# x loaded once and cast on chip, another order in the last attention's rows, and other norms in the last token tile

## The diff under test

The first load of x becomes eight float loads by SyncE's queue, cast chunk by chunk by ScalarE (even) and VectorE (odd); the first panel comes in two halves, and the later second load of x for tile 0 is gone. Norms square the mean on ScalarE from PSUM, and the ones are 1/1024, so that the product gives means. The last two norms of tile 3 (`bare`) subtract the mean straight from PSUM and leave the shift out. In tile 3 the rows of the attention have another order, the scores come in all pieces but the last and then the last, and the evictions of some units come after the exponentials. A small logarithm (PL) stands ahead of the output products and after the last up product. The norms spread in the fill of tiles 1 and 2 go at every fourth unit instead of every second.

```diff
+def bare(t, li):
+
+    return t == 3 and li > 0
...
-    return [(k, min(256, n - k), k // 256, 0 if k < 1024 else 1) for k in range(0, n, 256)]
+    last = 512 * (len(row_pieces(t, s)) - 1)
+    return [(k, min(256, n - k), k // 256, 0 if k < last else 1) for k in range(0, n, 256)]
...
-def score_halves(t, s):
+def score_parts(t, s):
+
     n = len(row_pieces(t, s))
-    return range(0, min(2, n)), range(2, n)
+    return (range(0, n), range(0)) if n <= 2 else (range(0, n - 1), range(n - 1, n))
...
-    return out + with_norm(mixed(convs[12:], ups(t + 1, 1)), t - 1, 2, 2, 2) + downs(t + 1, 1)
+    return out + with_norm(mixed(convs[12:], ups(t + 1, 1)), t - 1, 2, 2, 4) + downs(t + 1, 1)
...
+        if t == 3:
+            out += A + (turned(p, 0) if p else []) + (product(pp) if pp else []) + [("EX",) + row + (0,), ("EX",) + row + (1,)]
+            out += [("E" if kept_back(u) else "EV",) + u for u in A] + B + (turned(p, 1) if p else []) + (back(pp) if pp else []) + C
+            pp, p = p, row
+            continue
...
+def kept_back(u):
+
+    return u[0] == "D" or (u[0] == "C" and u[3] == 1)
...
+            out += [("PL",)]
...
-    out += with_norm([("D", 2, 2, n, part) for n in range(8 - HELD, 8) for part in range(2)], 3, 1, 2, 0)
-    out += with_norm([x for x in stage_ffn(3, 2)], 2, 2, 4, 2)
+    held = [("D", 2, 2, n, part) for n in range(8 - HELD, 8) for part in range(2)]
+    out += with_norm(held, 3, 1, 2, 0, False) + [("E",) + u for u in held]
+    units = stage_ffn(3, 2)
+    last = []
+    for i, x in enumerate(units):
+        last += [x] + ([("LF", 3, 1, (i - 3) // 2)] if 3 <= i < 19 and i % 2 else []) + ([("PL",)] if i == 2 * NJ - 1 else [])
+    out += with_norm(last, 2, 2, 32, 2)
...
+TAKEN = {x[1:] for x in PLAN if x[0] == "E"}
+TAKEN_V = {x[1:] for x in PLAN if x[0] in ("E", "EV")}
...
-                    b, before = any_bank(("LM", t, li, m), ("lnd", t, li, "mean" if m == 0 else "var"))
+                    b, before = any_bank(("LM", t, li, m), (("xc", t, li, 7) if bare(t, li) else ("lnd", t, li, "nmr")) if m == 0 else ("lnd", t, li, "var"))
...
-                for p in score_halves(t, s)[half]:
+                for p in score_parts(t, s)[half]:
...
-                    e.wait_ge(*at("expp", t, h, s, max(i for i, x in enumerate(row_exps(t, s)) if x[3] == half)))
+                    e.wait_ge(*at("expp", t, h, s, exp_of(t, s, chunks[-1] // 4)))
...
+                a1, a2 = accs(t, li)
+                e.wait_ge(*at("mm", "LM", t, li, 0))
+                e.activation(out=a1, in_=pbk[bank_of["LM", t, li, 0]][:, :], func=AF.Square).then_inc(*sig("msq", t, li))
...
+            for c in range(0, 8, 2):
+                e.wait_ge(*at("xq%d" % c))
+                e.copy(out=xb[0][:, c, :], in_=xf[:, c * T:(c + 1) * T]).then_inc(*sig("xca", c))
...
+                elif kind == "PL":
+                    e.activation(out=epst[:, 1:2], in_=epst[:, 0:1], func=AF.Ln).then_inc(*sig("lntab"))
...
-                    e.wait_ge(*(at("xfl", t) if w == 1 else at("xfn", t, 1, n)))
+                    e.wait_ge(*((at("xfl", t) if t > 0 else at("xq%d" % n)) if w == 1 else at("xfn", t, 1, n)))
...
-                if n > 0 and not (split and n == 8 - HELD):
+                if n > 0 and not (split and n == 8 - HELD) and not (bare(t, li) and n == 7):
                     add_square(t, li, n - 1)
-                if n == 7 or (split and n == 7 - HELD):
+                if n == 7 or (split and n == 7 - HELD) or (bare(t, li) and n == 6):
...
+            def centre(t, li, c):
+                x = xfc(t, li, c)
+                e.tensor_tensor(out=x, in0=x, in1=pbk[bank_of["LM", t, li, 0]][:, :], op=ALU.subtract).then_inc(*sig("xc", t, li, c))
...
+                e.wait_ge(*at("msq", t, li))
+                if bare(t, li):
+                    e.wait_ge(*at("mm", "LM", t, li, 0))
+                    centre(t, li, 0)
+                    centre(t, li, 1)
                 e.wait_ge(*at("mm", "LM", t, li, 1))
-                e.tensor_tensor(out=a2, in0=a1, in1=a1, op=ALU.mult).then_inc(*sig("lnd", t, li, "msq"))
-                e.wait_ge(*at("lnd", t, li, "msq"))
-                e.scalar_tensor_tensor(out=a2, in0=pbk[bank_of["LM", t, li, 1]][:, :], scalar=1.0 / D, in1=a2,
-                                       op0=ALU.mult, op1=ALU.subtract).then_inc(*sig("lnd", t, li, "var"))
+                e.tensor_tensor(out=a2, in0=pbk[bank_of["LM", t, li, 1]][:, :], in1=a1,
+                                op=ALU.subtract).then_inc(*sig("lnd", t, li, "var"))
+                if bare(t, li):
+                    centre(t, li, 2)
+                    centre(t, li, 3)
...
             def norm_shift(t, li):
+                if bare(t, li):
+                    return
                 a1, a2 = accs(t, li)
                 e.wait_ge(*at("rstd", t, li, 1))
-                e.scalar_tensor_tensor(out=a1, in0=a1, scalar=-1.0, in1=a2, op0=ALU.mult,
+                e.scalar_tensor_tensor(out=a1, in0=pbk[bank_of["LM", t, li, 0]][:, :], scalar=-1.0, in1=a2, op0=ALU.mult,
...
+                    if c > 3:
+                        centre(t, li, c)
+                    e.wait_ge(*at("xc", t, li, c))
+                    if c == 0:
+                        e.wait_ge(*at("rstd", t, li, 1))
+                    e.tensor_tensor(out=x, in0=x, in1=a2, op=ALU.mult).then_inc(*sig("xhat", t, li, c, 1))
+                    return
...
-                    e.wait_ge(*at("mm", "S", t, h, s, 1))
-                    e.tensor_reduce(out=bm[i][:, 0:4], in_=scores_at(t, h, s, 0, 1024).rearrange("p (a b) -> p a b", b=256),
+                    e.wait_ge(*at("mm", "S", t, h, s, last - 1))
+                    e.tensor_reduce(out=bm[i][:, 0:2 * last], in_=scores_at(t, h, s, 0, 512 * last).rearrange("p (a b) -> p a b", b=256),
                                     axis=AX.X, op=ALU.max).then_inc(*sig("bmax", t, h, s, 0))
...
-            for q in range(4):
-                if q == 0:
-                    feed(0)
-                e.dma_start(out=xb[0][:, 2 * q:2 * q + 2, :], in_=xTv[:, 2 * q:2 * q + 2, 0:T]).then_inc(*landed("xbq%d" % q))
-            e.memset(onesf[:], 1.0).then_inc(*sig("setup", "ones"))
+            first = wpk[0:128 * 2048].rearrange("(p f) -> p f", p=128)
+            e.dma_start(out=ring[0][:, 0:1024], in_=first[:, 0:1024]).then_inc(*landed("slot0", 0, "front"))
+            e.wait_ge(*at("slot0", 0, "front"))
+            e.dma_start(out=ring[0][:, 1024:2048], in_=first[:, 1024:2048]).then_inc(*landed("slot0", 0))
+            e.memset(onesf[:], 1.0 / D).then_inc(*sig("setup", "ones"))
...
+                e.dma_start(out=xf[:, c * T:(c + 1) * T], in_=xTv[:, c, 0:T]).then_inc(*landed("xq%d" % c))
...
-            e.wait_ge(*at("mm", "U", 0, 1, 4, 1))
-            load_x(0)
```

More of the change, by code:

```diff
@@ L384, in at @@
         return self.handle[name], self.known[(name,) + key]
-SIGNALS = ["mm", "silu", "gh", "hid", "resid", "sq", "acc", "lnd", "rstd", "xhat", "xbn", "xfn", "kt", "ks", "km", "qv",
+SIGNALS = ["mm", "silu", "gh", "hid", "resid", "sq", "acc", "lnd", "xc", "msq", "rstd", "xhat", "xbn", "xfn", "kt", "ks", "km", "qv",
            "vva", "vvd", "gsel", "bmax", "negm", "bias", "expp", "psc", "ta", "td", "rec", "dv", "ao", "cvh", "halo_in", "ub",
-           "halo_out", "tapa", "tap", "co", "sga", "gy", "mrg", "setup", "cons", "xfl", "vecl", "identl", "tril", "pastl"] + \
-          ["xbl%d" % t for t in range(1, NT)] + ["xbq%d" % q for q in range(4)] + ["slot%d" % i for i in range(NSLOT)] + \
+           "halo_out", "tapa", "tap", "co", "sga", "gy", "mrg", "setup", "cons", "lntab", "xca", "xcd", "xfl", "vecl", "identl", "tril", "pastl"] + \
+          ["xbl%d" % t for t in range(1, NT)] + ["xq%d" % c for c in range(8)] + ["slot%d" % i for i in range(NSLOT)] + \
           ["spw%d" % c for c in range(8)] + ["rl%d" % c for c in range(8)] + ["st%d" % c for c in range(8)]
@@ L528, in weight @@
                 gi = PANEL_NO[panel_key(unit, i)]
-                if here["panel"] != gi:
+                if gi == 0 and unit == ("U", 0, 1, 0, 0):
+                    if i == 0:
+                        e.wait_ge(*at("slot0", 0, "front"))
+                elif here["panel"] != gi:
                     e.wait_ge(*at("slot%d" % (gi % NSLOT), gi))
@@ L564, in first @@
                         def first(k):
-                            if k % 2 == 0:
-                                e.wait_ge(*at("xbq%d" % (k // 2)))
+                            e.wait_ge(*at("xca" if k % 2 == 0 else "xcd", k))
                     elif w == 1:
@@ L803, in norm_scale @@
             def norm_scale(t, li):
-                _, a2 = accs(t, li)
+                a1, a2 = accs(t, li)
+                e.wait_ge(*at("mm", "LM", t, li, 0))
+                e.activation(out=a1, in_=pbk[bank_of["LM", t, li, 0]][:, :], func=AF.Square).then_inc(*sig("msq", t, li))
                 e.wait_ge(*at("lnd", t, li, "var"))
@@ L900, in _ @@
             for x in PLAN:
+                if x in TAKEN:
```

(22 more changed lines are left out.)

## The computation

```python
for l in range(DEPTH):                       # DEPTH = 1, D_MODEL = 1024, D_FF = 2816, 8 heads of 128
    x = layer_norm(ALPHA * x + 0.5 * swiglu(x, ffn1_w_up[l], ffn1_w_down[l]), ln1_g[l], ln1_b[l])
    mix = hybrid_mixer(x, w_in[l], ...)      # block-sparse causal attention and a short convolution, gated
    x = layer_norm(ALPHA * x + mix, ln2_g[l], ln2_b[l])
    x = layer_norm(ALPHA * x + 0.5 * swiglu(x, ffn2_w_up[l], ffn2_w_down[l]), ln3_g[l], ln3_b[l])
```

## Where the time went without the edit

| | us |
|---|---|
| median of 3 runs | 1866.1 |
| lowest and highest | 1864.11 and 1922.83 |
| the profiled execution: its own time | 1864.06 |
| its span on the core shown (cores 1858.1 to 1862.5) | 1862.5 |
| busy: TensorE, VectorE, ScalarE, GpSimd | 1766.0, 1075.4, 721.0, 240.8 |
| idle of TensorE, 0 to 90 us | 30.4 |
| idle of TensorE, 1350 to 1550 us (last attention) | 19.1 |
| mean granted TensorE clock of each core | 0.985 to 0.986 |

### Its profile

One profiled execution on the slowest core, in us unless ns is written; L12 is line 12 of the kernel. 1 busy time (PEld: TensorE's weight loads), 2 busy tenths in 40 slices (PEclk: granted clock), 3 DMA queues, 4 the chain that ended last, 5 costly groups with the idle time before them and its releaser, 6 DMA issues.

```text
span 1862.5 us, 30857 instructions; the slowest of 8 cores (1858.1 to 1862.5 us)
## 1 busy us (share of the span) xinstructions
PE 1766.0 (95%) x9712; PEld 877.4 (47%) x9712; DVE 1075.4 (58%) x2007; ACT 721.0 (39%) x1553; POOL 240.8 (13%) x459
## 2 busy tenths in 40 slices
PE   6899999999999999999999989999989899898995
PEld 2344544445544444444655534544455555543442
DVE  1125456557555675556766667655767676537425
ACT  1114333344422332253544354434455555514312
POOL 2111111111111111111111101111100000011110
PEclk9999999999999999999999999999999999999997
DMA  9999999999999899999889979999965555798892
GB/s 149 182 168 158 189 174 140 155 200 161 141 137 152 145 179 170 148 201 164 129 128 138 147 121 170 140 153 186 160 103 81 80 86 86 129 148 142 150 169 66
DMA packets 86427, 271.12 MB, mean 146 GB/s; under 512 B 9344, under 2 KB 13440, under 8 KB 86272
## 3 DMA queue, kind: packets, MB, share of 16 engines
q0 software_dynamic: 68000, 235.50, 83.0%
q1 hardware_dynamic: 18272, 33.64, 5.9%
HBM read 487.80 MB, written 16.78 MB: 271 GB/s over the span
## 4 chain that ended last, share of the span: by engine, by line
PE 79%; DVE 10%; issue 5%; ACT 4%; DMA 2%; DVEq 0%; POOL 0%; ACTq 0%; POOLq 0%
PE scr L542 35%; PE pb L542 33%; PE pb L674 3%; PE scr L622 2%; DMA ring<-wpk 2%; PE pb L701 2%; PE scr L656 1%; ACT P L846 1%; PE pb L622 1%; DVE bm L1069 1%; DVE bm L1075 1%; PE pb L696 1%; PE scr L658 1%; DMA xb<-xT 1%; PE scr L595 1%
## 5 line engine op out<-in xcount | busy, mean ns | idle before, releaser
L542 PE MATMUL pb<-xb,ring 128*128 128x512 bf16 x2480 | 580.4, 382 | 5.6 <-DVE tb L936 3.2
L542 PE MATMUL scr<-xb,ring 128*128 128x512 bf16 x2192 | 508.6, 383 | 31.8 <-DMA xb<-xT 14.2
L1199 POOL DMA_DIRECT2D ring<-wpk x441 | 233.6, 531 | 1570.2 <-PE scr L542 621.3
L542 PEld LDWEIGHTS pb<-xb,ring 128*128 128x128 bf16 x2480 | 236.9, 98 | 272.3 <-issue 16.8
L542 PEld LDWEIGHTS scr<-xb,ring 128*128 128x128 bf16 x2192 | 212.4, 99 | 288.5 <-issue 52.2
L542 PE MATMUL pb<-hF,ring 128*128 128x512 bf16 x804 | 181.4, 379 | 0.0
L542 PE MATMUL scr<-hF,ring 128*128 128x512 bf16 x796 | 179.1, 379 | 1.3 <-DVE hF L1149 1.3
L801 ACT ACTIVATE tb<-xf 128x512 f32<-128x512 f32 x80 | 50.4, 631 | 231.7 <-DVE xf L974 197.7
L542 PEld LDWEIGHTS scr<-hF,ring 128*128 128x128 bf16 x796 | 76.7, 98 | 89.7 <-issue 3.2
L542 PEld LDWEIGHTS pb<-hF,ring 128*128 128x128 bf16 x804 | 77.0, 98 | 86.6
L945 DVE TENSOR_TENSOR hF<-tb,scr 128x512 bf16<-128x512 f32 x76 | 52.1, 686 | 107.2 <-PE scr L542 99.1
(11 more groups left out here) (141 smaller groups left out, 1871.4 us busy)
## 6 DMA issues: line engine op xcount, KB each, us to landing
ring<-wpk POOLq DMA_DIRECT2D x441, 512.0 KB, 10.2
xf<-xT SPq DMA_DIRECT2D x4, 2048.0 KB, 30.7
spill<-xf SPq DMA_DIRECT2D x32, 256.0 KB, 14.6
hF<-spill SPq DMA_DIRECT2D x24, 256.0 KB, 13.8
outT<-xf SPq DMA_DIRECT2D x24, 256.0 KB, 10.4
xb<-xT POOLq DMA_DIRECT2D x3, 1024.0 KB, 14.9
KT<-spill SPq DMA_DIRECT2D x8, 256.0 KB, 6.3
outT<-KT SPq DMA_DIRECT2D x8, 256.0 KB, 2.9
```

Source lines behind the costliest of these rows:

```text
L542: ins = e.matmul(pbk[b][:, :], lhsT=w[:, c0:c0 + 128], rhs=rhs(i), start=(opens and i == 0), stop=(closes and i == last), skip_group_check ...
L1199: e.dma_start(out=ring[slot][:], in_=src).then_inc(*landed("slot%d" % slot, gi))
```

## Expected

The prediction took TensorE, busy for 95% of the span, to bound the kernel; 12 + 8 + 7 + 6 - 2 = 31 us saved, so 1866 - 31 = 1835 us, with a range of 1822 to 1851 us.

## Measured

The kernel now needs 1.5% less time.

The kernel after the change took 1837.6 us (median of 4 runs, 1836.96 to 1838.54), against 1866.1 us before: 28.5 us less, a ratio of 0.9851 with a 95% interval of 0.9832 to 0.9870.

The account below looks back on a forecast made before the run.

Parts of the forecast that it names:

- Start: Start of the kernel: x loaded once in chunks beside half a panel, first product at about 8 us; 12 us saved.
- the 14.2 us of waits for x: Start: the first product's four waits for cast loads of x, 14.2 us, which the chunked single load should shorten.
- 8.6 us of waits for panels: Start: later waits for weight panels, mostly one, placed shortly after the second float load of x was issued.
- No later stall: Start: after small waits while the ring fills, TensorE should not stall again; part of the 12 us saved.
- the old wait: Start: most of the 8.6 us for weight panels, said to come shortly after the second load of x was issued.
- Last attention: Last attention: turning ahead of the product, turning back behind it, hide waits; 8 us of these and their neighbours.
- The two waits named: Last attention: TensorE's waits for the division, 6.9 us, and for the turned probabilities, 5.4 us, to be hidden.
- Norm of tile 3 and what follows: Last attention's norm: the wait for bfloat16 rows goes, 5 us, plus an estimated 2 us from the clock.
- Tail: After the last product: table load, shift and 2.8 us of passes leave, parallel sums give 1 us; sum 6 us.
- Costs of held banks: Against the gains: the mean's bank held until the shift, and deferred evictions holding banks; 2 us lost.

## Review

### Why the prediction came out near the time, and which of its terms did not

The forecast was 31 us less, in a range of 1822 to 1851 us, and the measurement is 28.5 us less, 1837.6 us. That it came so near is in part luck: the start and the last attention were forecast 8.3 us too high, and the norm, the tail and the other norms came out 5.6 us better than forecast. Measured by cutting both traces at TensorE's sums for the norms, mean of the eight cores:

- **Start, forecast 12 us, measured 8.2 us: the mis-sized term, and by another way than told.** The forecast had the first product at about 8 us instead of 12 us. It started at 10.2 to 13.6 us, 1.6 to 1.9 us after the half weight panel that it needs had landed through the casting DMA queue. Half a panel took 6.8 to 10.3 us from issue to landing (8.5 us on average) where the whole panel had taken 7.2 to 8.7 us (7.7 us), and with most of x's loads held back it still took 6.1 to 7.9 us. By the 33rd product the new start was 1.1 us ahead (24.0 against 25.1 us). The rest came from the dropped second load of x: from there to the first norm's sums TensorE waited 2.8 us instead of 8.4 us and its granted clock averaged 0.990 instead of 0.974. With that load alone put back, the waits were 8.7 us and the clock 0.973, the sums started at 148.9 us, as before the change (148.4 us), instead of 140.2 us, and the kernel took 7.1 us longer. So the 14.2 us of waits for x were the wrong row to bank on; the row beside it, 8.6 us of waits for panels, was the one that moved. "No later stall" failed too: a wait of 3.95 us for a panel stayed, where 6.62 us had been. Nor did the old wait stand shortly after the second load's issue: the load was issued at 35.6 us and landed at 69.8 us, and the wait ended at 79.8 us.
- **Last attention, forecast 8 us, measured 3.5 us.** The two waits named did go (6.9 us for the division, 5.4 us for the turned chunks), and with the old order and the old place of the evictions back the stretch grew by 8.2 us, to 377.1 us. Two costs took back over half of what these and the neighbouring waits gave. Scores waited for exponentials 6.8 instead of 4.6 us. And the products that fill TensorE between the attention's steps waited for their PSUM banks, held by the later evictions, 7.0 instead of 2.8 us on average of the cores. A third cost is argued and not shown: in the old order the stretch is 4.7 us longer than before the change, and what is left there of the change to these rows is the split of the scores into three pieces and one, with the first turning's wait for fewer exponentials; the forecast gave it no price.
- **Norm of tile 3 and what follows, forecast 5 us of waits and 2 us of clock, measured 8.0 us.** The mechanism is right and the size nearly: TensorE's idle time in the stretch fell from 7.0 to 2.0 us, the waits of 5.1 us for the bfloat16 rows being gone, and the other 3.0 us go with the clock, whose granted mean rose from 0.976 to 1.00 over the stretch, and from 0.93 to 1.00 over the 50 us around the waits. The prediction listed the causes without weights. With the evictions and the float rows back in their old places alone the stretch grew by 6.8 us, with the norm in its long form alone by 1.5 us. ScalarE had paced the rows: a bfloat16 and a float row for each chunk took 1.61 us, twice the 0.80 us of the row that TensorE needed.
- **Tail, forecast 6 us, measured 6.2 us.** The table load (1.28 us), the shift (0.69 us) and four passes of 0.69 us left the chain as told; the long form alone cost 3.7 us of it. The Trainium skill, "ScalarE: Activation LUTs", section "What ACT_TABLE_LOAD costs", puts the load itself at about 1283 ns and a drain of about 1380 ns on top; the load's 1.28 us agrees with the trace. The drain is not on this chain: before, 1.37 us passed from the end of the variance (1843.60 us) to the start of the logarithm (1844.97 us), now 0.09 us, so the table loaded ahead saved 1.28 us.
- **Costs of held banks, forecast 2 us lost.** For the banks that hold a norm's mean nothing of the kind was measured: the stretches that hold the other norms gave 2.4 us together (2.6 + 0.2 - 0.4), and with those norms at every second unit instead of every fourth the stretch in tile 1 gave back 1.4 us and the next one gained 0.4 us. For the deferred evictions the cost was real and larger: the 4.2 us of added waits for banks in the last attention, which are inside its 3.5 us.

The main cause of the 28.5 us is thus the order of work around the last tile's two norms together with their shorter form and the table loaded ahead (14.2 us of the span: 8.0 us at the first of them, where the bfloat16 rows no longer keep TensorE waiting and its clock no longer falls, and 6.2 us in the tail). Then comes the load of x that is no longer made (7.2 of the 8.2 us at the start), then the order of the last attention's rows (3.5 us net). At the first of the two norms the new place of the evictions and float rows counts most: 6.8 us when it alone was undone.

### What to carry to other kernels

Before a forecast counts on a shorter first transfer, look in a trace for what a small transfer takes at that point: here half a panel took hardly less than a whole one (7.5 against 7.7 us on average) with the fewest loads beside it, and more (8.5 us) with x's loads beside it. Ask of every load what it takes from the stream beside it: a load that nothing seemed to wait for cost 7 us through late panels and the clock that fell behind them. Where an engine writes two results for each chunk and only one is waited for, write that one for all chunks first and move the other behind; here that, with four evictions moved too, gave 6.8 us where fewer passes gave 1.5 us. An eviction put off takes a bank from the next product: with two banks to share, that gave back 4.2 us. Give every edit of a bundle its own price, or such a cost stays hidden in it.

### What the runs showed of the hardware that was not expected

The first casting transfer of a launch took 6.1 to 7.9 us for half a panel with two loads of 256 KB beside it, 6.8 to 10.3 us with eight (7.3 to 11.8 us in the run with the second load of x put back, whose first 30 us are the same), and 7.2 to 8.7 us for a whole panel with four casting loads of x behind it: halving its size hardly made it faster. Loads of 256 KB on the other queue landed 2.7 us after issue at the earliest, and up to 22.4 us after it when six panels of 512 KB had been issued on the casting queue. The Trainium skill, "DMA: Bandwidth & Descriptors", section "Queues, rings and completion order", says that a DMA engine takes packets from its queues in turn. The 22.4 us agree with a small load that shares its engines with many panels, but it was also the last of six such loads on its own queue, and no run here parts the two.
In the list of TensorE's waits the first product is put down to GpSimd's memset because TensorE waits for the ones, which GpSimd now writes only after its own wait for the half panel; on that core they were written at 12.79 us, the product started at 13.52 us, and the half panel had landed at 11.7 us, so this adds at most 1.8 us there, and at most 1.9 us on any core.
The granted clock went with TensorE's short waits: in the stretch of tile 3's norm before the change there were five of them, 5.1 us in all, and the clock's fall from 2.4 to 1.2 GHz cost 3.4 us more; without them it stayed at 1.00; with 3.8 us of idle time back it cost 3.0 us again.
